# The opening of a two-block network on one core: the first scale and shift by column blocks, three output tiles open together

**Trace summary.** The page is one execution under the profiler, slowest core; times in us unless marked ns, Lnnn a source line. Parts: engine busy times, 40 slices in busy tenths (PEclk is TensorE's granted clock), DMA queues, the critical chain, the costliest instruction groups (busy, mean ns, idle before and its releaser), DMA issues.

```text
span 3171.3 us, 43885 instructions
## 1 busy us (share of the span) xinstructions
PE 3118.1 (98%) x18144; PEld 2475.1 (78%) x18144; DVE 1709.1 (54%) x2547; ACT 1208.3 (38%) x1923; POOL 477.7 (15%) x407
## 2 busy tenths in 40 slices
PE   9999999999999999999999999999999999999999
PEld 7777678877777888887777788888878887678887
DVE  6965556845456443347877544335474334554433
ACT  4355534535552422234344432223252224542221
POOL 0022112003110311113222021111001001021110
PEclk8999999999999999999999999999999999999999
DMA  6765233436331323333200033333323323033232
GB/s 247 246 188 141 67 107 121 122 112 169 101 107 60 93 94 99 96 116 104 67 3 2 34 113 113 100 94 99 94 87 98 95 92 92 15 97 97 96 100 80
DMA packets 103497, 321.62 MB, mean 101 GB/s; under 512 B 10488, under 2 KB 26116, under 8 KB 101124
## 3 DMA queue, kind: packets, MB, share of 16 engines
q1 hardware_dynamic: 80564, 275.82, 27.4%
q10 hardware_dynamic: 22736, 43.00, 5.1%
HBM read 311.41 MB, written 9.72 MB: 101 GB/s over the span
## 4 chain that ended last, share of the span: by engine, by line
PE 86%; DVE 4%; ACT 3%; issue 1%; POOL 0%; DMA 0%; ACTq 0%; DVEq 0%; POOLq 0%
PE acc L498 72%; PE acc L1600 1%; PE acc L2623 1%; PE acc L2609 1%; PE aux L1911 1%; PE aux L1922 1%; PE acc L1935 1%; PE acc L2110 1%; PE aux L2099 1%; PE aux L3411 1%; DVE ssd_ex L1497 1%; DVE w_lo L409 0%; ACT w_hi L402 0%; PE aux L230 0%; PE aux L3443 0%
## 5 line engine op out<-in xcount | busy, mean ns | idle before, releaser
L498 PE MATMUL acc<-op_hi,w_hi 128*128 128x512 f32 x2624 | 1068.3, 407 | 5.1 <-DVE op_lo L1230 2.0
L402 ACT ACTIVATE w_hi<-raw 128x1024 fp32r<-128x1024 f32 (+2 forms) x476 | 494.2, 1038 | 1469.1 <-PE acc L498 1458.3
L498 PE MATMUL acc<-op_lo,w_hi 128*128 128x512 f32 x2624 | 1024.7, 391 | 0.0
L498 PE MATMUL acc<-op_hi,w_lo 128*128 128x512 f32 x2624 | 1024.6, 390 | 0.0
L409 DVE TENSOR_TENSOR w_lo<-raw,w_hi 128x1024 fp32r<-128x1024 f32 (+2 forms) x476 | 577.3, 1213 | 250.6 <-ACT w_hi L402 250.2
L498 PEld LDWEIGHTS acc<-op_hi,w_hi 128*128 128x128 f32 x2624 | 493.7, 188 | 145.9 <-issue 47.0
L498 PEld LDWEIGHTS acc<-op_lo,w_hi 128*128 128x128 f32 x2624 | 494.2, 188 | 105.4 <-issue 9.8
L498 PEld LDWEIGHTS acc<-op_hi,w_lo 128*128 128x128 f32 x2624 | 493.3, 188 | 105.9
L498 PE MATMUL acc<-ffn_hi,w_hi 128*128 128x512 f32 x800 | 311.4, 389 | 0.0
L498 PE MATMUL acc<-ffn_hi,w_lo 128*128 128x512 f32 x800 | 311.2, 389 | 0.0
L498 PE MATMUL acc<-ffn_lo,w_hi 128*128 128x512 f32 x800 | 311.2, 389 | 0.0
(11 more groups left out here) (615 smaller groups left out, 3535.5 us busy)
## 6 DMA issues: line engine op xcount, KB each, us to landing
raw<-in_w SPq DMA_DIRECT2D x436, 512.0 KB, 3.6
late_ada<-in_ada ACTq DMA_DIRECT2D x32, 512.0 KB, 4.3
raw<-in_w SPq DMA_DIRECT2D x32, 384.0 KB, 3.1
ssd_ex<-cum ACTq DMA_DIRECT2D x16, 512.0 KB, 5.4
ssd_ex<-cum ACTq DMA_DIRECT2D x16, 384.0 KB, 6.1
ada<-in_ada ACTq DMA_DIRECT2D x4, 1024.0 KB, 14.2
ada<-in_ada SPq DMA_DIRECT2D x4, 1024.0 KB, 23.0
ssd_ex<-cum ACTq DMA_DIRECT2D x16, 256.0 KB, 5.2
```

The costliest lines, as they stand in the source:

```text
L402: act.activation(self.w_hi[g % AHEAD][:, 0:k, :], self.raw[s][:, 0:k, :], ACT.Copy).then_inc(self.split_hi.handle, 1)
L498: mm = pe.matmul(self.bank(s, g), w[:, k, :], a[:, k, 0:s.n], start=(k == 0 and q == 0), stop=(k == k_tiles - 1 and q == 2))
```

**Starting point.**

| what | value |
|---|---|
| median of 3 runs | 3171.65 us (3170.07 to 3174.78) |
| the profiled execution's own time | 3173.09 us |
| its span in the trace | 3171.3 us |
| TensorE busy | 3118.1 us, 98% of the span |
| VectorE, ScalarE, GpSimd busy | 54%, 38%, 15% |
| mean granted TensorE clock | 0.996 of full speed |
| chain that ended last: TensorE, VectorE, ScalarE | 86%, 4%, 3% |
| transfers of `ada` | 8 of 1024 KB, 4 on each of two queues |

**Reference program.**

```python
def _layer(x, c, ...):
    mod = jax.nn.silu(c) @ w_ada + b_ada
    shift, scale, gate = jnp.split(mod, 3, axis=-1)
    h = _rmsnorm(x, norm_g) * (1.0 + scale[:, None, :]) + shift[:, None, :]
    proj = h @ w_in
    (rq, rk, rv, rg, xbc, dt_raw, z, fq, fk, fv, fg, f_raw) = jnp.split(proj, IN_OFFSETS, axis=-1)
    ...
```

**Patch.** The first scale and shift are computed by four column blocks of 256 features, so that both are known for two feature blocks at a time. The host lays out `ada` in that order; a transfer is still 1024 KB. Of the eight row blocks of a scale part VectorE sums six, TensorE multiplies the other two; all of shift is multiplied on TensorE. The squares of `x` are added on VectorE, and TensorE sums the total over partitions with four matmuls (32 before). Eleven idle matmuls stand at the start, two later; those between the column sums are gone. The first three tiles take each step k together as its operand becomes ready; the two last steps are taken tile by tile. The second segment's first tile uses another bank. The three first weight pieces are loaded between the first and the second part.

```diff
 class Linear(Stage):
+        def opened():
+            core, opening, ready = self.core, self.tiles[:AHEAD], self.tiles[0][0].ready
+            for k in range(KD - 2):
+                for i, (s, u, g, k_tiles, *_) in enumerate(opening):
+                    yield self.opening(k, i)
+                    if k == 0:
+                        pe.wait_ge(core.split_done.handle, g + 1)
+                    if i == 0:
+                        pe.wait_ge(*ready(k))
+                    product(s, g, k, k_tiles)
+            for i, (s, u, g, k_tiles, *_) in enumerate(opening):
+                yield self.opening(KD - 2, i)
+                for k in range(KD - 2, KD):
+                    if i == 0:
+                        pe.wait_ge(*ready(k))
+                    mm = product(s, g, k, k_tiles)
+                mm.then_inc(core.tile_done.handle, 1)
 class Startup(Stage):
-            for g in range(2):
-                core.load_piece(sp, g)
+            self.gains.load(sp, 0, 0)
+            core.load_piece(sp, 1)
+            for part in range(1, self.gains.parts):
+                self.gains.load(sp, part, 0)
...
+            self.gains.load(act, 0, 1)
+            core.load_piece(act, 0)
+            core.load_piece(act, 2)
+            for part in range(1, self.gains.parts):
+                self.gains.load(act, part, 1)
...
-            for i in range(4):
+            for i in range(11):
                 self.idle(pe)
-            for i, j in enumerate(LANDING):
-                yield 3.1 + 0.1 * i
-                self.idle(pe)
...
+            pe.wait_ge(*self.added.ge(KD - 1))
+            for t in range(NT):
+                mm = pe.matmul(self.core.aux[0][:, t:t + 1], self.core.ss[0][:, t * P:(t + 1) * P],
+                               self.core.c("ones")[:, 0:1], start=(t == 0), stop=(t == NT - 1), skip_group_check=True)
...
+                dve.tensor_tensor(core.ss[0][:, :], first, core.squares[:, j, :], ALU.add).then_inc(*self.added.inc())
+class FirstGains(Stage):
+    PER, SUMMED = 2, 6
+    AT = (12.0, 15.0, 18.0, 21.0)
...
+        def sums():
+            for part in range(self.parts):
+                yield self.AT[part] - 0.9 if part else 1.0
...
+                dve.wait_ge(*self.landed[part][1].ge(16))
+                slot, out = self.slots[part][1], self.sums[part % 2]
+                for k in range(self.SUMMED):
+                    if k == 0:
+                        ins = dve.tensor_scalar(out, slot[:, k, :], core.cond[:, 0:1], None, ALU.mult)
+                    else:
+                        dve.wait_ge(*self.stepped.ge(part * self.SUMMED + k))
+                        ins = dve.scalar_tensor_tensor(out=out, in0=slot[:, k, :], scalar=core.cond[:, k:k + 1],
+                                                       in1=out, op0=ALU.mult, op1=ALU.add)
+                    ins.then_inc(*self.stepped.inc())
...
+        def products(slot, bank, part, ks, stop):
+            for k in ks:
+                for i in range(self.PER):
+                    j = part * self.PER + i
+                    for rows in (slice(0, HD), slice(HD, P)):
+                        mm = pe.matmul(bank[rows, j:j + 1], slot[:, k, i * P + rows.start:i * P + rows.stop],
+                                       core.cond[:, k:k + 1], ...)
+        def scales():
+            for part in range(self.parts):
+                yield self.AT[part] - 0.95 if part else 5.1
+                pe.wait_ge(*self.landed[part][1].ge(16))
+                products(self.slots[part][1], self.scale_bank, part, range(self.SUMMED, KD), False)
+                yield self.AT[part] - 0.94 if part else 6.8
+                pe.wait_ge(*self.stepped.ge((part + 1) * self.SUMMED))
...
+        def shifts():
+            for part in range(self.parts):
+                yield self.AT[part] - 1.0 if part else 5.0
...
+                mm = products(self.slots[part][0], self.shift_banks[part % 2], part, range(KD), True)
+class FirstNormIn(Stage):
+    def time(self, j, lag, step):
+        part, i = divmod(j, FirstGains.PER)
+        return FirstGains.AT[part] + lag + step * i
+        # VectorE: scaled at time(j, 0.3, 0.02), low part at time(j, 0.5, 0.1); ScalarE: high part at time(j, 0.35, 0.03)
+    def product_time(self, k, tile):
+        return self.time(k, 0.9, 1.2) + 0.1 * tile
-                Segment(NXBC, core.op, self.conv, banks=banks),
+                Segment(NXBC, core.op, self.conv, banks=[core.acc[3], *(banks[::-1] * NXBC)[:NXBC - 1]] if self.l == 0 else banks),
-    linear = Linear(core, segments, at=25.0)
+    linear = Linear(core, segments, at=25.0, opening=norm0.product_time)
-    later.free, later.bank_free = [norm0.src.ge(KD)], [linear.freed_of(0)]
+    later.free, later.bank_free = [norm0.src.ge(KD)], [linear.freed_of(0), linear.freed_of(1)]
```

More of the change, by code:

```diff
@@ L428, with __init__ @@
 class Linear(Stage):
-    def __init__(self, core, segments, at=0.0):
+    def __init__(self, core, segments, at=0.0, opening=None):
+        self.opening = opening
         self.core, self.tiles, self.taken, self.starts, self.banks = core, [], [], [], []
@@ L480, in pe, with product @@
     def pe(self, pe):
+        def product(s, g, k, k_tiles):
+            core = self.core
+            hi, lo = s.moving
+            w_hi, w_lo = core.w_hi[g % AHEAD], core.w_lo[g % AHEAD]
+            for q, (w, a) in enumerate(((w_hi, hi), (w_hi, lo), (w_lo, hi))):
+                mm = pe.matmul(self.bank(s, g), w[:, k, :], a[:, k, 0:s.n],
+                               start=(k == 0 and q == 0), stop=(k == k_tiles - 1 and q == 2))
+            return mm
+        def opened():
[15 more added lines that the diff above has]
+                mm.then_inc(core.tile_done.handle, 1)
         def matmuls():
             core = self.core
-            for s, u, g, k_tiles, start, _, step in self.tiles:
+            for s, u, g, k_tiles, start, _, step in self.tiles[AHEAD if self.opening else 0:]:
                 yield start
@@ L496, in matmuls @@
                         pe.wait_ge(*s.ready(k))
-                    for q, (w, a) in enumerate(((w_hi, hi), (w_hi, lo), (w_lo, hi))):
-                        mm = pe.matmul(self.bank(s, g), w[:, k, :], a[:, k, 0:s.n],
-                                       start=(k == 0 and q == 0), stop=(k == k_tiles - 1 and q == 2))
+                    mm = product(s, g, k, k_tiles)
                     if s.release and u == s.count - 1 and k < k_tiles - 1:
@@ L502, in matmuls @@
                 mm.then_inc(core.tile_done.handle, 1)
-        return (matmuls(),)
+        return (opened(), matmuls()) if self.opening else (matmuls(),)
     def act(self, act):
@@ L939, in loads @@
             yield 4.0
-            for g in range(2, RING):
+            for g in range(AHEAD, RING):
                 core.load_piece(sp, g)
@@ L962, in work @@
             for i, j in enumerate(LANDING):
+                if i == KD // 2:
+                    act.activation(self.root_first[:, :], core.norm_eps[:, :], ACT.Sqrt)
                 if i % (KD // 2) == 0:
@@ L965, in work @@
                 act.activation(core.squares[:, j, :], core.x[:, j, :], ACT.Square).then_inc(*self.squared.inc())
-            yield 15.0
-            for g in range(2):
+            for g, when in enumerate((8.3, 8.4, 12.65)):
+                yield when
                 core.split_piece_hi(act, g)
@@ L986, in sums @@
             pe.wait_ge(*self.idle_set.ge(1))
-            for i in range(4):
+            for i in range(11):
                 self.idle(pe)
-            for i, j in enumerate(LANDING):
-                yield 3.1 + 0.1 * i
-                self.idle(pe)
[L992 to L998, removed]
+            yield 3.5
+            pe.wait_ge(*self.ones.ge(16))
+            pe.wait_ge(*self.added.ge(KD - 1))
+            for t in range(NT):
+                mm = pe.matmul(self.core.aux[0][:, t:t + 1], self.core.ss[0][:, t * P:(t + 1) * P],
+                               self.core.c("ones")[:, 0:1], start=(t == 0), stop=(t == NT - 1), skip_group_check=True)
             mm.then_inc(*self.summed.inc())
-            yield 9.5
-            pe.wait_ge(*self.vec.ge(16))
+            yield 12.2
             for i in range(2):
@@ L1049, in first_weights @@
             dve.memset(core.ones_row[:, :], 1.0).then_inc(*self.rows.inc())
[L1050 to L1053, removed]
+            yield 0.6
+            for i, j in enumerate(LANDING[1:]):
+                dve.wait_ge(*self.squared.ge(i + 2))
+                first = core.ss[0][:, :] if i else core.squares[:, LANDING[0], :]
+                if i:
+                    dve.wait_ge(*self.added.ge(i))
+                dve.tensor_tensor(core.ss[0][:, :], first, core.squares[:, j, :], ALU.add).then_inc(*self.added.inc())
+            for g, when in enumerate((7.0, 12.4, 12.7)):
+                yield when
+                core.split_piece_lo(dve, g)
             yield 29.0
             dve.wait_ge(*self.tables.ge(self.n_tables))
-            yield 30.4
```

(137 more changed lines are left out.)

9 lines of the change are left out of this document (2 added, 7 removed).

**Outcome.** The kernel needs nearly the same time, 0.22% more.

The changed kernel takes 3179.41 us (median of 10 runs, 3176.76 to 3180.20); the kernel before, run beside it, 3172.55 us (10 runs, 3170.05 to 3174.78). The ratio is 1.0022, interval 1.0013 to 1.0030: 6.9 us slower, where 3163 us was forecast. The profiled execution took 3179.72 us, its span is 3177.9 us.

What follows compares the result with a forecast made beforehand. TensorE bounds the span, VectorE's chain the opening: 13 + 4 x 6.7 = 40, plus 4, is 44 us against 59; less 3 to 4 for clock and 2 for crowding, a gain of about 9 us: 3163 us, range 3156 to 3170.

Steps and rivals of the forecast that it cites:

- 44 us at best: End of the first three tiles: VectorE's chain to 40 us plus 4 us for the last 18 products, against 59.
- a preamble of 41 us: Kernel start: TensorE limits the whole span, but its first product comes only at 40.89 us, after all scale and shift.
- The first part of scale and shift: Opening transfers: x, small tables and the first part, about 4.5 MB at 426 GB/s, land near 13 us.
- four times 6.7 us: VectorE's chain in the opening: four parts in series after 13 us, ending at 40 us.
- 6.7 us per part: VectorE per part: six row sums about 0.45 us each, two scalings and two low parts at 0.75, about 1 handovers.
- The 176 column matmuls: TensorE in the opening: 0.05 us each, 9 us, fitting with 16 us of products between VectorE's work.
- The clock was to cost 3 to 4 us: Opening: TensorE is thin before the first product, so part of the products run at half rate, 3 to 4 us more.
- Three tiles that end together: Behind the opening: three tiles ending together crowd VectorE's later work, costing some 2 us.
- The way that the prediction named to the other side: Opening: gaps between parts hold the clock at 0.50, 41 us from 20 us on; about 3175 us; slower had 0.05.

**Why the prediction was wrong.**

The cause of the 6.9 us: the column blocks let products start 12 us earlier (28.8 against 40.9 us), but the last operand, which all three opened tiles need, is made 8.6 us later (VectorE's last low part ends at 53.9 us, before at 45.4), and the three tiles end together at 55 to 58 us. The first tile's result, on which ScalarE and VectorE go on, comes 6 us later than before (the weight split behind it starts at 56.2 against 50.1 us). The three results then queue on ScalarE, so that TensorE waits 3.65 us for a bank, and right behind the wait its clock is 0.50 for 3.4 us. TensorE starts its fourth tile 2.1 us earlier than before, its fifth 1.7 us and its sixth 3.3 us later. The first step of the convolution that follows, VectorE's first tap, is 4.1 us late, and VectorE stays 3.6 us late through the next 1300 us. That part is read off the trace, and the kernels that ran bear it out: in the six that open three tiles and keep all other work, the split behind the first tile was 4.6 to 7.0 us late and VectorE's lag far behind it 1.8 to 5.6 us, in the same order. No run took TensorE's wait away with three tiles open.

The other 3.0 us of the profiled difference arise far behind, nearly all at 1520 us and from 2736 us on, where the clock was 0.50 for 3.4 us more each time than before. The code there is unchanged. Three of the kernels that ran, the changed one among them, had the fall near 1520 us and lost 1.5 to 1.6 us there, the others none; whether the change causes these falls is open.

The step that failed: the prediction added up TensorE's work to the end of the third tile, 44 us at best and some 47.5 us with a slower clock, against 59 before, and let the time follow from this end but for 2 us. The third tile ended at 57.8 us, so of some 11.5 us 2.1 were left, since the first part and the pace of the parts were sized too small; and this end was not what counted, since the first tile's end and ScalarE's order behind it turned the 2.1 us into a lag of 3.6 us.

Point by point.

- TensorE was taken as the limit, with a preamble of 41 us in front of its first product. That holds for the kernel before. To take the third tile's end on TensorE as what counts does not: it came 2.1 us earlier, and the kernel was slower. When the products of two of the three tiles in the opening were replaced by discarded ones, so that about 8 us of TensorE's work moved behind the first tile, the kernel was only 2.2 us slower than the changed one.
- The first part of scale and shift was to land near 13 us. This was too early: TensorE's column matmuls waited for it until 17.9 us. The amount was right, 4.3 MB had moved by 13 us where the sum had 4.5, but all parts and three weight pieces were issued on two queues in the first 6 us, and by 17.9 us 6.4 MB had moved. The late landing itself cost TensorE only 0.32 us, as the sums of squares held it up to 17.6 us.
- The parts were to end at 13 us and four times 6.7 us. The sum left out that the first scaling also needs the norm's factor. That came at 25.1 us, behind the sums of squares (from 15.8 us), the first columns (4.4 us) and the spreads of the factor (2.1 us), in one order on TensorE. The first part's low parts end at 29.4 us; by the prediction at 19.7. This is the largest error of the sum.
- 6.7 us per part became 8.2, 7.8 and 8.6. VectorE's own rows fill 7.3 (with a weight split in it), 6.2 and 6.2 us of this, near the forecast; it waits 0.9, 1.6 and 2.4 us more for column matmuls that stand behind products in TensorE's order. Moving the columns in front of the products left 4.0 of these 4.8 us and brought 1.6 us in the median, within the spread of the runs.
- The 176 column matmuls were to take 9 us, 0.05 us each, and to fit beside VectorE's chain. The trace has two instructions for each, so the 192 instructions in 9.3 us from which the price was read were 96 matmuls, at 0.10 us, most of them at half the clock. The 176 took 13.6 us, 5.0 of them for the first part at half the clock.
- The clock was to cost 3 to 4 us in the opening. The place was right: it was at 0.50 from 15.4 to 29.0 us and again for 3.4 us from 42.7. Three more idle matmuls in front of the sums brought the first tap forward by 1.5 us.
- Three tiles that end together were to crowd VectorE's later work, at some 2 us. Crowding was seen, but on ScalarE, and it was larger. From a third tile 2 us early to a tap 4 us late are 6 us. Cutting VectorE's taps to a quarter left the difference between the two kernels at 6.65 us, and a wait of 3.64 us was still there, so the trace puts it down to ScalarE's queue and the late first result. ScalarE split the fifth tile's weights at 58.57 us, behind an activation that waited for VectorE, though the second tile had ended near 56.4.

The Trainium skill, page "TensorE: Matmul & The Clock Gate", section "Architectural detail: the array is 16× 32×32, not 1× 128×128", says that ScalarE and VectorE take their queues strictly in order; the trace agrees, with that split at 58.57 us.

The way that the prediction named to the other side, a clock at 0.50 for the whole opening, is not what happened (17 of the first 58 us, as long as before the change). It did happen when one tile was opened alone: 0.50 from 34 to 61 us, 3185.6 us. So the changed kernel is slower, as that way had it, but by another mechanism.

What stays open: no run brought the first tap back to its old place with three tiles open, so that the time would then fall below that of the kernel before is not shown. Whether the other bank of the second segment or the later weight transfers cost something of their own was not tested either.

**What to carry to other kernels.**

An earlier start of the limiting engine does not by itself shorten a kernel. Here products began 12 us earlier, but opening three outputs together moved the first result 6 us later and handed all three at once to engines that take their work in order. Ask when the first result comes, not only when the last does. When a preamble is cut into blocks, follow each block through every engine's order, and list all inputs of the first one; here it was a factor that the change did not speed up.

**What the runs showed of the hardware.**

An idle matmul of 128x512 in f32 runs in two passes, 0.43 us each at full clock. The first four passes of the changed kernel, up to 5.1 us, took 0.85 to 1.02 us each, so 11 idle matmuls took TensorE from 1.48 to 13.0 us. Column matmuls kept TensorE busy 3.68 of 4 us from 16 to 20 us, where the granted clock was 0.50.

The times of one kernel spread with its clock: with 14 idle matmuls it took 3174.75 to 3184.07 us, with mean clocks from 0.998 to 0.994. Differences of 1 to 2 us between such kernels are not resolved by their medians. In the profile of the changed kernel the clock fell at 1520 us (0.66 in the five us, below), where it was 1.00 in the kernel before:

```profile
1520.00:1525.00 5.00, 5.00 (x22) 3.89 (x19) 3.31 (x5) 0.00 (x0) 1.89 (x1) 0.66 0.36 105
```
